# The last 128 of 512 columns of the closing norm worked out by ACT and GpSimd, the other 384 by DVE

### What is the reference?

```python
x = layer_norm(DN_ALPHA * x + ffn(x), ln3_g[l], ln3_b[l])      # x (1, 512, 1024) float32

def layer_norm(x, g, b):
    mu = jnp.mean(xf, axis=-1, keepdims=True)
    var = jnp.mean(jnp.square(xf - mu), axis=-1, keepdims=True)
    return (xf - mu) * lax.rsqrt(var + LN_EPS) * g + b
```

### What was edited?

The columns of the closing norm are divided anew. DVE keeps the first 256 and the next 128. ACT takes the last 128 out of PSUM as mean minus value, ahead of its two steps for the standard deviation. GpSimd multiplies them by the gain, then by `istd`, and takes the product from the shift. DVE's second instruction waits until ACT has read the bank. The store of the second half waits for DVE and for GpSimd's third step. Three groups of semaphores of DVE's other stages are also put together under shared names; the instructions of those stages stay.

```diff
+DVE_COLS = ((0, PART), (PART, PART + P))          # PART = 256, P = 128
+POOL_COLS = slice(PART + P, 2 * PART)
...
             act.wait_ge(both_ready, 1)
+            fn(y[:, POOL_COLS], ps[:, B_DN[1], P:PART], ACT.Identity, scale=-1.0, bias=both[:, 0:1]).then_inc(apart_ready, 1)
             fn(gap[:, :], both[:, 0:1], ACT.Square, scale=-1.0, bias=mv[:, 0:1]).then_inc(gap_ready, 1)
             act.wait_ge(gap_ready, 1)
             fn(std[:, :], gap[:, :], ACT.Sqrt, bias=both[:, 1:2]).then_inc(std_ready, 1)
             act.wait_ge(y_ready, 2)
+            act.wait_ge(pool_steps, 3)
             store(act, 1)
...
-            for i in range(2):
-                cols = slice(i * PART, (i + 1) * PART)
-                v.scalar_tensor_tensor(y[:, cols], ps[:, B_DN[i], 0:PART], both[:, 0:1], ln_gain[:, cols], ALU.subtract,
+            for i, (c0, c1) in enumerate(DVE_COLS):
+                cols = slice(c0, c1)
+                if i:
+                    dve.wait_ge(apart_ready, 1)
+                v.scalar_tensor_tensor(y[:, cols], ps[:, B_DN[i], 0:c1 - c0], both[:, 0:1], ln_gain[:, cols], ALU.subtract,
                                        ALU.mult).then_inc(gain_steps, 1)
             dve.wait_ge(std_ready, 1)
             v.reciprocal(istd[:, :], std[:, :]).then_inc(istd_ready, 1)
             dve.wait_ge(istd_ready, 1)
-            for i in range(2):
-                cols = slice(i * PART, (i + 1) * PART)
+            for i, (c0, c1) in enumerate(DVE_COLS):
+                cols = slice(c0, c1)
                 dve.wait_ge(gain_steps, i + 1)
                 v.scalar_tensor_tensor(y[:, cols], y[:, cols], istd[:, :], ln_shift[:, cols], ALU.mult, ALU.add).then_inc(y_ready, 1)
...
+            own = y[:, POOL_COLS]
+            pool.wait_ge(row_ready, 2)
+            pool.wait_ge(apart_ready, 1)
+            g.tensor_tensor(own, own, ln_gain[:, POOL_COLS], ALU.mult).then_inc(pool_steps, 1)
+            pool.wait_ge(pool_steps, 1)
+            pool.wait_ge(istd_ready, 1)
+            g.tensor_scalar(own, own, istd[:, :], None, ALU.mult).then_inc(pool_steps, 1)
+            pool.wait_ge(pool_steps, 2)
+            g.tensor_tensor(own, ln_shift[:, POOL_COLS], own, ALU.subtract).then_inc(pool_steps, 1)
```

More of the change, by code:

```diff
@@ L380, in build @@
         x_read = sem("x_read")
-        sc_steps = sem("sc_steps")
+        dve_steps = sem("dve_steps")
         sco_ready = sem("sco_ready")
@@ L386, in build @@
         gh_ready = sem("gh_ready")
-        mixed = sem("mixed")
         merged_ready = sem("merged_ready")
@@ L397, in build @@
         dg_last = sem("dg_last")
-        unfold_steps = sem("unfold_steps")
+        pool_steps = sem("pool_steps")
+        apart_ready = sem("apart_ready")
         unfolded = sem("unfolded")
@@ L1245, in short_conv @@
                 dve.wait_ge(x_read, c + 1)
-                step(v.tensor_tensor(prod[:, :], xs[:, c % 2, 0, :], xs[:, c % 2, 1, :], ALU.mult), sc_steps)
-                step(v.tensor_scalar(cv[:, :], prod[:, 2:N68], col(C_SW, c), None, ALU.mult), sc_steps)
+                step(v.tensor_tensor(prod[:, :], xs[:, c % 2, 0, :], xs[:, c % 2, 1, :], ALU.mult), dve_steps)
+                step(v.tensor_scalar(cv[:, :], prod[:, 2:N68], col(C_SW, c), None, ALU.mult), dve_steps)
                 for k in (1, 2):
                     step(v.scalar_tensor_tensor(cv[:, :], prod[:, 2 - k:N68 - k], col(C_SW + 8 * k, c), cv[:, :], ALU.mult,
-                                                ALU.add), sc_steps)
+                                                ALU.add), dve_steps)
                 v.tensor_tensor(sco[:, c, T66], cv[:, :], xs[:, c % 2, 2, 2:N68], ALU.mult).then_inc(sco_ready, 1)
@@ L1339, in _ @@
                 dve.wait_ge(tile_done, N_SCO + 4 * k + 4)
-                step(v.tensor_tensor(sg_sc[:, half_of(k), :], sg_sc[:, half_of(k), :], quarter(B_SCO[k], T66), ALU.mult), mixed)
+                step(v.tensor_tensor(sg_sc[:, half_of(k), :], sg_sc[:, half_of(k), :], quarter(B_SCO[k], T66), ALU.mult), dve_steps)
             for (k0, k1), bank in zip(MERGED, (*B_LO, B_LO_LAST)):
@@ L1343, in _ @@
                 dve.wait_ge(tile_done, N_LO + k1)
-                step(v.tensor_tensor(sg_lru[:, k, :], sg_lru[:, k, :], quarter(bank, T66, k1 - k0), ALU.mult), mixed)
+                step(v.tensor_tensor(sg_lru[:, k, :], sg_lru[:, k, :], quarter(bank, T66, k1 - k0), ALU.mult), dve_steps)
                 v.tensor_tensor(merged[:, k, T66], sg_lru[:, k, :], sg_sc[:, k, :], ALU.add).then_inc(merged_ready, 1)
@@ L1390, in unfold @@
                 f = ps[:, B_FOLD[i], 0:FOLD * N68].rearrange("p (c t) -> p c t", t=N68)
-                step(v.tensor_copy(folded[:, :, :], f[:, :, N66:N68]), unfold_steps)
+                step(v.tensor_copy(folded[:, :, :], f[:, :, N66:N68]), ln_steps)
                 for c in range(FOLD):
                     ins = v.scalar_tensor_tensor(dst[:, c, :], mean[:, :], folded[:, c, 0:1], f[:, c, 0:N66], ALU.mult, ALU.subtract)
-                step(ins, unfold_steps)
-                step(v.tensor_tensor(dst, dst, over_k(rstd[:, :], FOLD), ALU.mult), unfold_steps)
+                step(ins, ln_steps)
+                step(v.tensor_tensor(dst, dst, over_k(rstd[:, :], FOLD), ALU.mult), ln_steps)
                 for c in range(FOLD):
```

### What did one profiled run look like?

The page is one execution under the profiler, slowest core; times in us unless marked ns, Lnnn a source line. Parts: engine busy times, 40 slices in busy tenths (PEclk is TensorE's granted clock), DMA queues, the critical chain, the costliest instruction groups (busy, mean ns, idle before and its releaser), DMA issues.

```text
span 316.6 us, 10171 instructions; the slowest of 8 cores (314.1 to 316.6 us)
## 1 busy us (share of the span) xinstructions
PE 292.2 (92%) x4590; PEld 243.3 (77%) x4590; DVE 143.3 (45%) x301; ACT 130.7 (41%) x243; POOL 12.7 (4%) x42
## 2 busy tenths in 40 slices
PE   8699999899999988899999797999999999996683
PEld 8488888788888877899999687999957667665251
DVE  2667377879678867621462235102614021120203
ACT  3734767757777486601171134111334132130220
POOL 0043000000000000000110000000200000000000
PEclk9999999999999999999999999999999999999998
DMA  6999999999999999999999999999999999999991
GB/s 176 311 334 328 342 335 327 313 336 338 335 350 335 343 331 336 330 336 316 327 338 342 327 342 333 344 325 317 333 326 344 341 338 330 344 328 349 321 310 39
DMA packets 16606, 101.70 MB, mean 321 GB/s; under 512 B 1842, under 2 KB 2226, under 8 KB 6067
## 3 DMA queue, kind: packets, MB, share of 16 engines
q1 hardware_dynamic: 16272, 99.87, 94.5%
q10 hardware_dynamic: 292, 1.19, 1.2%
HBM read 100.79 MB, written 0.26 MB: 319 GB/s over the span
## 4 chain that ended last, share of the span: by engine, by line
DMA 89%; SPq 8%; PE 1%; DVE 1%; issue 1%; DVEq 0%
DMA ring<-in_stream 65%; DMA over_mem<-in_stream 12%; DMA more<-in_stream 9%; SPq L558 7%; DMA more<-in_single 2%; SPq L563 1%; PE ps L895 1%; SPq L555 0%; DVE dev L1495 0%; SPq L577 0%; DVE dev L1503 0%; DVE stats L1486 0%; PE ps L935 0%; DVEq L224 0%; DVE mv L1488 0%
## 5 line engine op out<-in xcount | busy, mean ns | idle before, releaser
L601 PEld LDWEIGHTS ps<-xw,ring 128*64 128x64 f32 x1536 | 46.7, 137 | 6.3 <-issue 6.3
L601 PE MATMUL ps<-xw,ring 128*64 128x68 f32 x1536 | 48.8, 224 | 1.3 <-issue 1.3
L601 PE MATMUL ps<-act,ring 128*64 128x68 f32 x1344 | 46.8, 225 | 3.0 <-issue 2.1
L601 PEld LDWEIGHTS ps<-act,ring 128*64 128x64 f32 x1344 | 42.8, 137 | 7.0 <-issue 5.1
L621 PE MATMUL ps<-x_hi,lw_hi 128*128 128x512 f32 x64 | 25.9, 404 | 2.7 <-DVE lw_lo L1205 2.7
L622 PE MATMUL ps<-x_lo,lw_hi 128*128 128x512 f32 x64 | 25.0, 391 | 0.0
L623 PE MATMUL ps<-x_hi,lw_lo 128*128 128x512 f32 x64 | 24.9, 389 | 0.0
L607 PE MATMUL ps<-act,ring 128*128 128x68 f32 x192 | 24.0, 278 | 0.0
L607 PEld LDWEIGHTS ps<-act,ring 128*128 128x128 f32 x192 | 22.3, 191 | 0.9
L1237 DVE SCALAR_TENSOR_TENSOR u<-ps,par,u 128x511 f32<-128x511 f32 (+2 forms) x24 | 17.9, 747 | 2.7 <-ACT u L1013 2.1
L1467 DVE TENSOR_SCALAR gs<-gs,edge 128x8 f32<-128x8 f32 x6 | 1.4, 232 | 34.6 <-ACT gs L1140 34.6
(11 more groups left out here) (224 smaller groups left out, 483.9 us busy)
## 6 DMA issues: line engine op xcount, KB each, us to landing
ring<-in_stream SPq DMA_DIRECT2D x61, 1024.0 KB, 9.5
more<-in_stream SPq DMA_DIRECT2D x10, 1024.0 KB, 9.5
over_mem<-in_stream SPq DMA_DIRECT2D x10, 1024.0 KB, 9.2
ring<-in_single SPq DMA_DIRECT2D x18, 512.0 KB, 17.5
ring<-in_xt SPq DMA_DIRECT2D x3, 512.0 KB, 8.0
more<-in_single SPq DMA_DIRECT2D x3, 512.0 KB, 8.1
ring<-in_gates SPq DMA_DIRECT2D x2, 512.0 KB, 17.5
mem_t<-in_memt ACTq DMA_DIRECT2D x1, 1024.0 KB, 11.3
```

Of the source, the lines that this page charges most:

```text
L601: ins = mm(o[c:c + COLS], w[:, c:c + COLS], rhs, start=first, stop=last)
```

### How long did it take before?

| what | before |
|---|---|
| time, median of 3 runs | 319.57 us (319.25 to 319.67) |
| the profiled execution's own time | 318.38 us |
| its span, slowest core (core 5) | 316.6 us |
| spans of the 8 cores | 314.1 to 316.6 us |
| PE, DVE, ACT, GpSimd busy | 92%, 45%, 41%, 4% |
| DMA on the chain that ended last | 89% |

### Did it help?

About level: a run takes 0.4% more time than it did.

The changed kernel took 320.40 us (median of 22 executions, 319.82 to 321.95), the kernel before 319.27 us in the same series (median of 22). The ratio is 1.004, with a 95% interval of 1.0028 to 1.0052: the change makes the kernel slower, by 0.9 to 1.7 us, 1.1 us in the medians. Executions in which the cores of a die showed a lower granted clock and a longer span, as one of the kernel before with 348.74 us at a clock of 0.83, are left out of every ratio and median.

The account below looks back on a forecast made before the run. The prediction took the weight stream to bound the kernel almost to the end, then a tail of serial waits. A second store 0.25 to 0.3 us later, with 0.05 us for contention, gave 0.3 us slower: 319.9 us, range 319.4 to 320.6 us.

Parts of the forecast that it names:

- the sum: Closing tail: second store issued 0.25 to 0.3 us later, with 0.05 us for contention, giving 0.3 us slower.
- A tail where each instruction waits for another, so any nanosecond moved there moves the time: Tail behind the weight stream: instructions wait on one another, so any nanosecond moved changes the time.
- `istd` 0.15 us later through ACT's read: Tail: ACT's added 128-column instruction ahead of the standard deviation lets `istd` start at about 313.4 us, 0.15 us later.
- Half of DVE's last instruction taken off: DVE's second closing instruction of 256 columns: half of it leaves DVE, worth about 0.2 us.
- DVE finishing its 384 columns when it had finished 512 before: DVE's end in the tail: its 384 columns still finish at about 314.3 us, as before.
- the series of GpSimd: Behind `istd`: GpSimd's two serial steps, 0.53 and some 0.44 us, with two hand-overs of about 0.04 us, take 1.05 us.
- 0.53 us: GpSimd's step by `istd`: taken to last as long as an earlier 128-column instruction by a scalar, 0.53 us.
- 0.05 us on contention: Tail where GpSimd and DVE work at once: both could take longer, with 0.05 us added as the likely case.
- GpSimd's two steps take only the 0.2 to 0.3 us of its small ones: GpSimd behind `istd`: short steps send the second store out 0.2 us earlier, time 319.3 us; chance of faster 0.06.

### Why was the prediction right in direction and short in size?

The main cause of the 1.1 us: the last 128 columns go through a series on GpSimd that takes 1.52 us behind `istd` (the reciprocal of the standard deviation), where DVE alone had been done with all 512 columns 0.91 us behind it. That excess of 0.61 us, `istd` starting 0.12 us later and a hand-over to the store's queue longer by 0.05 us add to 0.78 us. In the changed kernel the second store is issued 2.88 us after the start of `both` (the instruction that opens this part of the tail), within 0.01 us on every core, against 2.09 us before: 0.79 us, and the core's span ends 0.76 us later. With GpSimd's three instructions taken out of the changed kernel it was 2.08 us again and the time that of before (ratio 0.9988, 0.9958 to 1.0017). With GpSimd's series added alone to the kernel before, on spare columns, it was 2.75 us. On top of this the time lies 2.35 us above the slowest core's span, against 1.86 us before (2.33 against 1.87 us on one chip): some 0.5 us outside the records, which also came with GpSimd's instructions (2.19 us with the series alone, 1.90 us in the changed kernel without them). The two add to 1.3 us, within the measured 0.9 to 1.7 us. That the series on GpSimd causes both is shown by taking it out and by adding it alone; what makes up the 0.5 us is not.

The prediction was 319.9 us, 0.3 us slower, within a range of 319.4 to 320.6 us. The measured 320.4 us lies in the range and on the forecast side, but it is a loss beyond 0.2%, where the prediction had given 0.67 to a difference within 0.2% and 0.27 to slower. The forecast loss was a quarter of the measured one. What kept the measured time inside was the range's upper end, 1.0 us above the time before, and not the sum. Point by point:

- "A tail where each instruction waits for another, so any nanosecond moved there moves the time": this held: the tail repeats within 0.01 us on all cores, and of the 0.79 us by which the second store came later 0.76 us reached the end of the span.
- `istd` 0.15 us later through ACT's read: it was 0.12 us. In the kernel before, the standard deviation had been ready 0.18 us before `istd` started, because DVE was still busy with its second 256 columns; that slack took half of the 0.25 us by which ACT came later.
- Half of DVE's last instruction taken off, put at about 0.2 us: it was 0.13 us (0.88 to 0.75 us).
- DVE finishing its 384 columns when it had finished 512 before: right without GpSimd beside it (second store at 2.08 us, DVE's pair 0.75 us). Beside GpSimd the pair took 0.86 us.
- The step that failed in size is the series of GpSimd: 1.05 us from the end of `istd` to its last result. It took 1.52 us: 0.18 us of hand-over where 0.04 us had been put, 0.81 us for the step by `istd` instead of 0.53 us, 0.08 us between the two instructions instead of 0.04 us, and 0.45 us for the last one, where 0.44 us had been worked out. The 0.53 us came from a row with a constant and another stage. With DVE held back the step took 0.60 us, with a constant beside DVE 0.75 us. So contention with DVE, whose last instructions run at the same time, gives 0.21 us and the column of scalars 0.06 us. The prediction had put 0.05 us on contention, although in the kernel before DVE's product of 264 columns already took 0.66 us beside GpSimd and 0.42 us right behind it.
- The sum also let the store go out at the moment GpSimd ends. The hand-over from GpSimd to ACT's queue is 0.09 us more, where it had been 0.04 us behind DVE in the kernel before.
- Missing from the sum altogether: the 0.5 us outside the span. No row of the kernel before could show it, since GpSimd ended its work there some 90 us before the end.
- "GpSimd's two steps take only the 0.2 to 0.3 us of its small ones", the way to a faster kernel: neither step came near it (0.81 and 0.45 us).

What stays open is which event outside the records takes the 0.5 us. With GpSimd's three instructions added to the kernel before and run some 70 us before the end it was 0.15 us, in the tail without a store waiting for them 0.35 us, and with one late wait of GpSimd and no work 0.06 us, against 0.05 us in the changed kernel without those instructions. The Trainium skill lists in Runtime: NRT & Kernel Launch, section on the preamble and postamble, a barrier behind the kernel in which all engines are waited for, of about 1.5 us. No run here shows it or ties the 0.5 us to it.

### What carries over to other kernels?

Splitting a short elementwise step by columns pays only if the helper's whole series, hand-overs included, ends before the main engine would have ended with all columns, and it can gain no more than what it takes off the main engine. Here 128 columns fewer took 0.13 us off DVE's last two instructions (0.88 to 0.75 us), and GpSimd needed 1.52 us for them from the end of `istd`, where DVE had needed 0.91 us for all 512 columns. A duration read from another stage need not hold beside a busy neighbour: look for a row where both engines work at once. For a change of under 1 us in a tail behind an uneven stream, measure from a fixed event on each core and compare the time minus the span too, since a cost can lie outside the records.

### What did the runs show of the hardware?

- Hand-overs at this end of the kernel: from `istd` to DVE's next instruction 0.04 us, from `istd` to GpSimd's 0.18 us, the latter with DVE idle or busy.
- At 128 columns of float32, GpSimd's product of a tensor with a column of scalars is slower than its product of two tensors even alone: 0.60 against 0.45 us, with DVE held back in the tail and where the same instructions ran some 70 us before the end. Beside DVE's two last instructions it takes 0.81 us.
- The contention goes both ways and depends on the pair. DVE's two instructions of 384 columns took 0.75 us alone, 0.86 us mostly beside the step by a column, and 0.99 us started together with GpSimd's product of two tensors, whose own 0.45 us did not change. The pair of 512 columns went from 0.88 to 0.99 us beside the step by a column.
- The time above the slowest span lay within 0.2 us of its median in each kernel, where single times lay up to 3 us from theirs. It rose by 0.15 to 0.5 us with three more instructions of GpSimd, more when they ran in the last 2 us of the tail than some 70 us before the end.
